# A four-layer transformer kernel: in its second layer, half of the output projection goes into the recurrence, and ten conditioning chunks go from there to the feed-forward parts

## The diff under test

Chunks in the order in which they are computed: 42, 16 and 14 instead of 36, 14 and 12 in the feed-forward parts of layers 0, 1 and 2, none beside the recurrence of layer 1. Four of the eight jobs of the output projection (rows 0 to 511: Fourier and the first half of the attention) become jobs of their own, with their own banks, multiplied in steps 0, 1 and 2 of the recurrence and added to `X` by VectorE one step later. The Fourier product, the attention's first two row tiles and two weight splits are made ahead of them, in the first steps. After the recurrence come the four other jobs, the first two row tiles of all four ahead of the two of the recurrence.

```diff
-    give(feed_forward(0, 36))
-    give(scan(1, 10))
-    give(feed_forward(1, 14))
-    give(feed_forward(2, 12))
+    give(feed_forward(0, 42))
+    give(feed_forward(1, 16))
+    give(feed_forward(2, 14))
     give(feed_forward(3, 4))
...
+EARLY_JOBS = {0: ((0, 0),), 1: ((0, 1), (1, 0)), 2: ((1, 1),)}
...
 TensorE, recurrence:
+                def early_job(j, t):
+                    h, k0 = out_loads(l)[j]
+                    need_parts(("wo", l, j))
+                    wh, wl = (w.rearrange("p (k c) -> p k c", k=4) for w in parts(("wo", l, j)))
+                    pe.wait_ge(*upto("early_low", l, t))
+                    pe.wait_ge(*drained("ff", l, 0))
+                    ps, r = open_bank("x1a", l, h, t), slice(P * t, P * t + P)
+                    for k in range(4):
+                        last = mm3(ps[:, :], (HTH[:, k, r], HTL[:, k, r]), (wh[:, k, :], wl[:, k, :]), k == 0, k == 3)
+                    last.then_inc(*made("product", "x1a", l, h, t))
...
+                if l:
+                    fourier_out(l, 0)
                 prepare(*steps[0])
...
                         last.then_inc(*made("product", "su", l, s))
+                    for job in EARLY_JOBS.get(n, ()) if l else ():
+                        early_job(*job)
                     for i in range(4):
                         beside(l, "scan", s, i)
...
 TensorE, output projection:
-                if l < 2:
                     fourier_out(l, 0)
+                for j, t in steps if l == 1 else ():
+                    if (j, t) == steps[-1]:
+                        mixed_turns(l, X_TILES)
+                    some(j, t, range(2))
                 for j, t in steps[:-1]:
-                    if (l, j, t) in ((0, 0, 0), (1, 1, 1)):
+                    if (l, j, t) == (0, 0, 0):
                         mixed_turns(l, X_TILES)
-                    some(j, t)
+                    some(j, t, range(2, 4) if l == 1 else range(4))
...
 VectorE:
+            def early_low(l, t):
+                dve.wait_ge(*upto("early_high", l, t))
+                c, r = ATT_COL[l], slice(P * t, P * t + P)
+                V.tensor_tensor(HTL[:, 2:4, r], U[:, t, c:c + 2 * P].rearrange("p (k c) -> p k c", k=2), as_float(HTH[:, 2:4, r]),
+                                ALU.subtract).then_inc(*made("early_low", l, t))
+
+            def early_drain(l, j, t):
+                h = out_loads(l)[j][0]
+                dve.wait_ge(*drained("g", l, "mix", 0, h))
+                ps = take("x1a", l, h, t)
+                link(V.tensor_tensor(ps[:, :], ps[:, :], grow[:, 0, 512 * h:512 * h + 512], ALU.mult))
+                x = X[:, t, 512 * h:512 * h + 512]
+                V.tensor_tensor(x, ps[:, :], x, ALU.add).then_inc(*made("drained_dve", "x1a", l, h, t))
...
                 for n in range(2):
                     gate_sum(n)
+                    if l and n == 0:
+                        early_low(l, 0)
+                        early_low(l, 1)
                     own_gates(n)
                     decays_low(n)
+                    if l and n == 0:
+                        fourier_out(l, 0)
...
                         decays_low(n + 2)
                     if s < 6:
                         step(n)
+                    if l and n in (0, 3):
+                        split(after_projection(l) if n == 0 else index["wo", l, 0] + HIGH)
+                    for job in EARLY_JOBS.get(n - 1, ()) if l else ():
+                        early_drain(l, *job)
```

More of the change, by code:

```diff
@@ L388, in out_closes, with first_late @@
     return out_loads(l)[j][1] + 4 == KO[l]
+def first_late(l):
+    return 2 if l == 1 else 0
+EARLY_JOBS = {0: ((0, 0),), 1: ((0, 1), (1, 0)), 2: ((1, 1),)}
 def out_steps(l):
     if l:
-        return [(j, t) for j in range(len(out_loads(l))) for t in X_TILES]
+        return [(j, t) for j in range(first_late(l), len(out_loads(l))) for t in X_TILES]
     return [(j, t) for tiles in (C_TILES, X_TILES) for j in range(3) for t in tiles] + [(3, t) for t in C_TILES + X_TILES]
@@ L763, in last_use @@
             if kind == "wo":
+                if key[2] < first_late(l):
+                    return upto("product", "x1a", l, out_loads(l)[key[2]][0], X_TILES[-1])
                 if not out_closes(l, key[2]):
@@ L1136, in _ @@
             fixed = {"fa": lambda l, g, d: NBANKS + (g + d) % 2, "fy": lambda l, g: NBANKS + g, "ff": lambda l, g: NBANKS + g,
-                     "m": lambda l, t, b: NBANKS + t % 2}
+                     "m": lambda l, t, b: NBANKS + t % 2, "x1a": lambda l, h, t: 2 * h + t}
             heads_fixed = {"qT": lambda l, t: NBANKS, "kT": lambda l, t, b: NBANKS + 1}
@@ L1671, in some @@
                     wh, wl = (w.rearrange("p (k c) -> p k c", k=4) for w in parts(key))
-                    if k0 + ks[0] == 0:
+                    start = 4 if l == 1 else 0
+                    if k0 + ks[0] == start:
                         banks_of[h, t] = open_bank("x1", l, h, t)
@@ L1678, in some @@
                         enter(t, k)
-                        last = mm3(ps[:, :], (HTH[:, k, r], HTL[:, k, r]), (wh[:, n, :], wl[:, n, :]), k == 0, k == KO[l] - 1)
+                        last = mm3(ps[:, :], (HTH[:, k, r], HTL[:, k, r]), (wh[:, n, :], wl[:, n, :]), k == start, k == KO[l] - 1)
                     if ks[-1] == 3 and out_closes(l, j):
@@ L2231, in attention, with early_high @@
                         probs(n)
+            def early_high(l, t):
+                for g in range(out_groups(l)):
+                    if t in group_tiles(l, g):
+                        act.wait_ge(*upto("attended", l, g))
+                c = ATT_COL[l]
+                nc.scalar.activation(HTH[:, 2:4, P * t:P * t + P], U[:, t, c:c + 2 * P].rearrange("p (k c) -> p k c", k=2), ACT.Copy) \
+                    .then_inc(*made("early_high", l, t))
             def attended_high(l, t):
@@ L2238, in attended_high @@
                 k, n, c = ATT_K[l], ATT_TILES[l], ATT_COL[l]
+                if l == 1:
+                    k, n, c = k + 2, n - 2, c + 2 * P
                 nc.scalar.activation(HTH[:, k:k + n, tokens_of(l, t)], U[:, t, c:c + P * n].rearrange("p (k c) -> p k c", k=n), ACT.Copy) \
@@ L2327, in recurrence @@
                     gates_open(n)
+                    if l and n == 0:
+                        early_high(l, 0)
+                        early_high(l, 1)
                     gates_closed(n)
+                    if l and n == 0:
+                        fourier_out(l, 0)
                 take_decays(0)
@@ L2346, in recurrence @@
                     head_seeds(l, 2, 8)
+                else:
+                    act.wait_ge(*upto("weighed", l, steps[-1][0], LEVEL_ORDER[-1]))
             def mixed_turns(l, t):
@@ L2367, in project_out @@
                     unit_squares(l, "ffn", 0, 0)
-                for j in range(len(out_loads(l)) - 1):
+                for j in range(1 if l == 1 else 0, len(out_loads(l)) - 1):
                     split(index[("wo", l, j)] + HIGH)
@@ L2498, in _ @@
                     if l < 2:
-                        fourier_out(l, g)
+                        if l == 0:
+                            fourier_out(l, g)
                         if g == 0:
                             head_seeds(l, 0, 8)
-                        if l == 1:
-                            split(after_projection(l))
                         for t in tiles:
@@ L2807, in project_out @@
                     if closing and (h, t) == (0, 0) and l < 3:
-                        split(index[("wo", l, 0)] + HIGH)
-                        if l == 1:
-                            split(index[("wo", l, 1)] + HIGH)
+                        split(index[("wo", l, int(l == 1))] + HIGH)
                     drain(h, t)
```

## The program it belongs to

```python
for l in range(DEPTH):                       # layers 0 and 1
    mod = silu(c) @ w_ada[l] + b_ada[l]      # 1024 x 6144, 24 chunks of 256 columns
    sh_a, sc_a, g_a, sh_f, sc_f, g_f = split(mod, 6)
    hx = rmsnorm(x) * (1 + sc_a) + sh_a      # the same for ctx with c_ctx
    ux = hx @ w_in[l]
    fx = fourier_mix(ux[:, 0:256], w_four[l])                    # 256 columns
    ax = attention(ux, uc)                                       # 512 columns
    rx = recurrence(ux, uc)                                      # 256 columns, both directions
    x = x + g_a * (concatenate([fx, ax, rx]) @ w_out[l])         # 1024 x 1024
    x = x + g_f * swiglu(rmsnorm(x) * (1 + sc_f) + sh_f, w_gate[l], w_up[l], w_down[l])
for i in range(DEPTH):                       # layers 2 and 3: the same shape, attention alone
    ...
```

## The kernel as it stood

| | |
|---|---|
| median of three runs | 1833.6 us |
| the profiled execution's own time | 1837.19 us |
| its span in the profile | 1835.3 us |
| busy in the span: TensorE, VectorE, ScalarE | 93%, 69%, 46% |
| chain of waits, by engine | TensorE 81%, VectorE 8%, DMA 4%, ScalarE 4% |

### Profiler output for the unedited kernel

The page is one execution under the profiler, slowest core; times in us unless marked ns, Lnnn a source line. Parts: engine busy times, 40 slices in busy tenths (PEclk is TensorE's granted clock), DMA queues, the critical chain, the costliest instruction groups (busy, mean ns, idle before and its releaser), DMA issues.

```text
span 1835.3 us, 25024 instructions
## 1 busy us (share of the span) xinstructions
PE 1711.7 (93%) x9438; PEld 1399.0 (76%) x9438; DVE 1268.2 (69%) x2218; ACT 838.1 (46%) x1626; POOL 84.3 (5%) x154
## 2 busy tenths in 40 slices
PE   4999888999999999999798999988899999979998
PEld 3778777798888888877677888776688877768886
DVE  1445977569998777478675788768577865767554
ACT  2523864343322332445644544457544545754442
POOL 1001042000000000001030000000000000000000
PEclk9899999999999999999788999999999999989999
DMA  9532022146577665243434877542497755246553
GB/s 300 191 115 77 22 93 70 54 131 188 184 235 230 211 205 168 81 140 98 138 94 132 279 265 268 197 134 50 144 291 242 241 194 162 70 138 211 179 170 128
DMA packets 270967, 299.19 MB, mean 163 GB/s; under 512 B 7984, under 2 KB 224800, under 8 KB 270720
## 3 DMA queue, kind: packets, MB, share of 16 engines
q1 hardware_dynamic: 269424, 293.44, 50.1%
q0 software_dynamic: 1424, 4.16, 1.0%
HBM read 296.52 MB, written 1.05 MB: 162 GB/s over the span
## 4 chain that ended last, share of the span: by engine, by line
PE 81%; DVE 8%; DMA 4%; ACT 4%; issue 3%; SPq 0%; DVEq 0%; ACTq 0%
PE bank L1163 78%; PE bank L1177 3%; DMA AWH<-in_w_ada 1%; DMA raw<-in_ffn_w_in 1%; DVE A L2989 1%; ACT whigh L1890 1%; DVE wlow L2534 1%; ACT A L2197 1%; DMA raw<-in_w_up 1%; DMA raw<-in_w_in 1%; DVE nmax L2962 0%; DVE SPARE L2551 0%; DVE PTA L2996 0%; DMA AWH<-in_ada_w 0%; DVE bank L3191 0%
## 5 line engine op out<-in xcount | busy, mean ns | idle before, releaser
L2534 DVE TENSOR_TENSOR wlow<-raw,whigh 128x2048 fp32r<-128x2048 f32 (+2 forms) x183 | 409.8, 2243 | 267.2 <-ACT whigh L1890 267.0
L1890 ACT ACTIVATE whigh<-raw 128x2048 fp32r<-128x2048 f32 (+2 forms) x183 | 344.4, 1882 | 349.4 <-PE bank L1163 167.7
L1163 PE MATMUL bank<-whigh,HTH 128*128 128x512 f32 (+1 forms) x1088 | 428.1, 394 | 22.8 <-issue 6.3
L1163 PE MATMUL bank<-whigh,HTL 128*128 128x512 f32 (+1 forms) x1088 | 418.7, 385 | 0.0
L1163 PE MATMUL bank<-wlow,HTH 128*128 128x512 f32 (+1 forms) x1088 | 418.6, 385 | 0.0
L1163 PEld LDWEIGHTS bank<-whigh,HTH 128*128 128x128 f32 x1088 | 208.2, 191 | 67.0 <-issue 27.4
L1163 PEld LDWEIGHTS bank<-whigh,HTL 128*128 128x128 f32 x1088 | 207.9, 191 | 41.0
L1163 PEld LDWEIGHTS bank<-wlow,HTH 128*128 128x128 f32 x1088 | 208.5, 192 | 38.4 <-issue 0.7
L1163 PE MATMUL bank<-whigh,hidden_high 128*128 128x512 f32 x440 | 173.7, 395 | 1.6 <-DVE wlow L2534 1.6
L1163 PE MATMUL bank<-whigh,hidden_low 128*128 128x512 f32 x440 | 171.5, 390 | 0.0
L1163 PE MATMUL bank<-wlow,hidden_high 128*128 128x512 f32 x440 | 171.3, 389 | 0.0
(11 more groups left out here) (263 smaller groups left out, 2193.9 us busy)
## 6 DMA issues: line engine op xcount, KB each, us to landing
raw<-in_ffn_w_in SPq DMA_DIRECT2D x88, 512.0 KB, 5.0
A<-in_ada_w SPq DMA_DIRECT2D x38, 1024.0 KB, 6.6
A<-in_w_ada SPq DMA_DIRECT2D x28, 1024.0 KB, 6.7
raw<-in_w_gate SPq DMA_DIRECT2D x44, 512.0 KB, 5.7
raw<-in_w_up SPq DMA_DIRECT2D x44, 512.0 KB, 7.9
raw<-in_ffn_w_out SPq DMA_DIRECT2D x20, 1024.0 KB, 5.1
raw<-in_w_down SPq DMA_DIRECT2D x18, 1024.0 KB, 6.7
raw<-in_w_in SPq DMA_DIRECT2D x14, 1024.0 KB, 6.1
```

The lines of the kernel that those rows point to most:

```text
L1163: return nc.tensor.matmul(out, lhsT, rhs, start=start, stop=stop, skip_group_check=True)
L1890: nc.scalar.activation(parts(loads[n])[0], raw_slot(loads[n]), ACT.Copy).then_inc(*made("split_high", loads[n]))
L2534: V.tensor_tensor(low, raw_slot(loads[n]), as_float(high), ALU.subtract).then_inc(*made("split_low", loads[n]))
```

## On the chip

Run time went up by 0.57%.

The kernel became slower: 1845.1 us median (1843.18 to 1849.56, seven runs) against 1833.6 us (1830.02 to 1841.55). The ratio of the times is 1.0057, with a 95% interval of 1.0036 to 1.0079. The forecast was 1822 us, range 1811 to 1834.

What follows compares the result with a forecast made beforehand. TensorE was taken to lead layer 1's chain of waits: gains of 18, 5.3 and 10.9 us less costs of 15 and 2, about 17; less 6 in layer 0 and 0 to 1 elsewhere, net 10 to 12 faster: 1822 us (1811 to 1834).

Steps and rivals of the forecast that it cites:

- TensorE waits about 6 us in layer 0.: Layer 0's feed-forward: six more chunks make the split ending at 520.5 us 6 us late, so TensorE waits about 6 us.
- Ten chunks out of the recurrence: 18 us.: Layer 1's recurrence: removing ten conditioning chunks, some 23 us in all, counted as 18 us gained as VectorE holds later steps.
- The early jobs cost 15 us, and 2 us at the start.: Layer 1's recurrence: 48 projection matmuls in steps 0 to 2 cost 15 us, extra operations before the first gates 2 us.
- the 17 us: Layer 1 as a whole: predicted to come out about 17 us shorter.
- The Fourier product 5.3 us, half the projection 10.9 us.: Layer 1: Fourier product moved into idle time before the recurrence saves 5.3 us; 48 matmuls leaving the projection's end, 10.9 us.
- Layers 1 and 2: 0 to 1 us.: Feed-forward of layers 1 and 2: four more chunks fall where VectorE has room, costing 0 to 1 us.
- The strongest way to the other side.: Half clock through recurrence, early jobs 20 us, VectorE-held steps unchanged, layer 0 waiting 12 us: about 1838 us; over 0.5% slower: 0.09.

## Review

### Why the prediction was wrong

The main cause: the kernel is slower because six more conditioning chunks were spread evenly over the feed-forward part of layer 0, where VectorE was already behind TensorE. That part became 12.7 us longer, more than the 7.7 us that layer 1's recurrence and output projection gained (5.7 to 9.8 us in four kernels with the same instructions there). The forecast had put the loss at 6 us and the gain at 17. With the chunks moved alone the kernel took 1846.4 us and that part 12.8 us more; with the projection moved alone it took 1834.3 us and that part was unchanged; with the whole change but the first twenty chunks at their old places it took 1838.0 us and that part 2.4 us more.

**"TensorE waits about 6 us in layer 0."** The mechanism was right, the price half of what it was. The waits sum to 6.9 us. But the first two, 2.09 and 1.56 us, were followed by 14 matmuls at the lower clock of 1.2 GHz, 0.43 us apart instead of 0.23: 2.8 us that the forecast left out, as it priced waits at their own length. Of the other 3.0 us, 2.4 to 2.5 stayed in the two runs in which TensorE did not wait (with most of the second vector's sums left out, and with the first twenty chunks at their old places); 1.3 us of them is the busy time of 12 more small matmuls for the conditioning sums, also left out. The Trainium skill, "TensorE: Matmul & The Clock Gate", section "HAM oscillation — how this bites in real kernels", describes a matmul kernel in which waits for transfers between groups of matmuls drop the clock, so that the next group starts cold. The trace agrees for the two waits near 479 us, with a granted clock of 0.83 from 480 to 500 us where the kernel before had 1.00; the third, a single wait of 2.72 us at 519 us, was followed by the full clock.

Nor were the waits where the forecast put them, at the weight split that ends at 520.5 us in the kernel before. They came from 478 us on, at a conditioning sum and at another split. The reason: on VectorE a two-vector chunk takes 7.0 us and the rest of a weight load 3.6 us, together 10.6 us (10.3 by their starts), against 10.9 us of TensorE for the load; a load with two such chunks takes 17.6 us. The new plan puts five loads with two chunks among the first nine (in the fifth, the chunks have one vector) instead of three. The forecast counted two one-vector chunks more, ahead of the ninth split. But ahead of the fifth, where TensorE first waited for long, the new plan has one two-vector chunk more than the old, and ahead of the seventh and eighth two. Of the split, 2.28 us for 2,048 elements a partition, the Trainium skill, "VectorE: DVE Perf Modes", section "The TRN2 errata", gives 2.291 us for a float32 add of that size; this trace agrees.

That VectorE's time was the cause, and not the loads, was shown by leaving seven of the second vector's eight operations out of the sums with every load in place: 1837.4 us, and none of these waits. That placing them behind the two-vector chunks is not enough was shown too: the six one-vector chunks from the thirteenth on still cost 8.4 us there, with a wait of 4.2 us at 552 us. VectorE of the kernel before had not caught up until about 566 us.

**"Ten chunks out of the recurrence: 18 us."** This is the step that failed most. With the chunks moved alone the recurrence and output projection became 3.9 us shorter. The forecast read TensorE's share of the chain of waits as its limit there. These are windows of the kernel before over its recurrence, up to just ahead of the first step with output and from there to its end (stretch, length, busy us of TensorE, weight loads, VectorE, ScalarE and GpSimd, then clock, DMA share, GB/s):

```profile
886.00:925.00 39.00, 28.94 (x203) 20.85 (x202) 25.96 (x71) 26.37 (x76) 8.93 (x18) 0.69 0.59 190
925.00:967.00 42.00, 38.40 (x374) 32.36 (x372) 28.14 (x83) 16.12 (x48) 9.76 (x21) 0.79 0.25 76
```

and of the kernel with the chunks moved alone over the same work (both end within 1 us of the start of the recurrence's last four matmuls of 64 columns, called its last read below):

```profile
897.50:930.50 33.00, 18.49 (x77) 16.11 (x76) 25.10 (x68) 23.59 (x62) 7.64 (x17) 0.64 0.00 1
930.50:976.00 45.50, 34.01 (x298) 31.46 (x298) 28.98 (x86) 14.08 (x36) 10.44 (x21) 0.71 0.00 1
```

TensorE lost 14.8 us of busy time; the time from the last attention product to the last read of the recurrence fell by 2.2 us, from 82.3 to 80.1. VectorE has the same 54 us in both. In the timelines TensorE waits in each step for VectorE or ScalarE, so the steps are a chain that passes between the engines, and the chunks' small matmuls stood largely beside it. The two halves differ: up to the first 64x64 product, which opens the steps with output, the time fell by 4.3 us (38.9 to 34.6), and from there to the last read it rose by 2.1 us (43.3 to 45.5). With fewer small matmuls the granted clock was lower there (0.71 where it was 0.79), which fits the rise; no run tells the clock's share apart.

**"The early jobs cost 15 us, and 2 us at the start."** The start cost nothing: the first product of the recurrence comes 7.29 us after the last attention product in both. The jobs themselves ran mostly at full clock; the first seven matmuls of 48 were at half. But with the chunks already gone, adding the early work made the last read of the recurrence 9.1 us later (89.2 against 80.1 us; 86.6 to 90.3 in four kernels with the same instructions). So the 17 us were too many, and their reason was wrong. About 5 us are VectorE's drains (it scales a product by the gate and adds it into `X`) and the split: with TensorE's work unchanged, but the four drains cut to one column and one split moved two steps on, the steps with output began 4.7 us earlier, and recurrence and projection took 108.3 us against 113.3 us in the quickest of those four kernels. In the kernel after it took 115.5 us; there the first batch of 64x64 products ran at half clock, 6.24 us instead of 3.34. The forecast priced the move of 48 matmuls and not that of their drains and splits, which went from a stretch where VectorE had room to the chain that sets the steps.

**"The Fourier product 5.3 us, half the projection 10.9 us."** These came close: 5.6 and 9.1 us. The time from the last read of the recurrence to the output projection fell from 7.6 to 2.0 us, and from there to the first product of the feed-forward from 33.3 to 24.3 us. With a last read 7.0 us later, this makes the 7.7 us of gain.

**"Layers 1 and 2: 0 to 1 us."** Layer 1's feed-forward became 4.9 us longer. The same plan gave 1.0 to 4.9 us in six profiled executions, and with the plan of before 0.0, so the two more chunks there cost something, on average 3.2 us. Layer 2's became 0.8 us longer. In the kernel after, in the chain of waits, VectorE's sum stands ahead of a conditioning load (the SPq row), and that ahead of the weight load in the same queue:

```profile
1135.06 0.50 DVE ACC L2599
1135.58 0.55 SPq L895
1136.17 9.86 DMA raw<-in_w_down
1146.05 1.93 ACT whigh L1919
```

That this order makes the loss there was not tried and stays open.

**"The strongest way to the other side."** The forecast's way to a slower kernel, 1838 us, named waits of 12 us in layer 0 and a recurrence that VectorE keeps as long as it was. These are the two places where the time was lost: 12.7 us longer, and a gain of 2.2 us for ten chunks up to the last read. But its third condition, early jobs at half clock, did not come, it gave no sum for the 1838 us, and the measured 1845.1 us lie 7 us above them. A kernel slower by over 0.5% had a chance of 0.09.

### What to carry to other kernels

Before work is put on an engine that another one outruns, find where it is behind: not its busy share, but the point at which it first idles for longer again (566 us here). Work added ahead of that point is paid in waits, and a wait can cost nearly as much again in clock; six more chunks cost 12.7 us spread from the start and 2.4 us behind it. And in a stretch of dependent steps the time for which the chain of waits names an engine is not time that can be removed: compare its busy time with the length, and count what the moved work drags along on the other engines.

### What the runs showed of the hardware that was not expected

A pair of waits of 2.09 and 1.56 us, with 0.64 us of small matmuls between them, was enough to bring a TensorE that had not waited over 0.3 us since 400 us to half clock for 14 matmuls of 512 columns. A single wait of 2.72 us in the same stretch was followed by the full clock (519 us). The waits came out alike to 0.04 us in three kernels that share the plan of this part, while the recurrence and output projection of layer 1, with the same instructions in four kernels, took 113.3 to 117.5 us. They parted at the first batch of 64x64 products: at full clock (3.34 us) the stretch took 113.3 and 113.4 us, at half clock (6.24 us) 115.5 and 117.5 us.
